# Column-strip modulation between the projections, and prompt attention in pairs of heads

### What is the reference?

```python
def ada_mod(c, w_ada, b_ada):                       # 9 condition rows: 8 samples and the prompt
    m = jax.nn.silu(c) @ w_ada + b_ada              # [9, 1024] @ [1024, 6144]
    return jnp.split(m[:, None, :], 6, axis=-1)

def band_attention(q, k, v, q_pos, k_pos, k_valid, rel_bias):
    s = jnp.einsum('nqhd,nkhd->nhqk', q, k) * (HEAD_DIM ** -0.5)       # HEAD_DIM 64, 8 heads
    s = s + rel_bias[:, rel][None]                                     # band of 576 keys
    s = jnp.where(k_valid[None, None, None, :], s, -1e30)
    p = jax.nn.softmax(s, axis=-1)
    return jnp.einsum('nhqk,nkhd->nqhd', p, v)

def trunk_layer(...):
    sh1, sc1, gt1, sh2, sc2, gt2 = ada_mod(c, w_ada, b_ada)
    h = rmsnorm(x, norm1_g) * (1 + sc1) + sh1
    q, k, v, cb, cc, cv, ga, gb = jnp.split(h @ w_in, IN_SPLITS, axis=-1)
    att = prompt_attention(q, k, v, rel_bias)       # 1024 prompt tokens; the samples use the caches
    conv_out, new_conv = short_conv(cb, cc, cv, conv_prev, conv_w, conv_b)
    mix = (sigmoid(ga) * (att @ w_pa) + sigmoid(gb) * (conv_out @ w_pb)) @ w_o
    x = x + gt1 * mix
    h2 = rmsnorm(x, norm2_g) * (1 + sc2) + sh2
    return x + gt2 * moe_ffn(h2, *route(h2, ...)), new_k, new_v, new_conv    # 32 experts, 2 per token
```

### What does the change do?

The stationary tile of the modulation is padded to 128x32, and four units of 512 columns are computed in four column strips of TensorE, each writing its own 32 partitions of one bank. The weights come in row blocks (1 MB: one k block, 2048 columns). The first third (shift and scale of norm 1) is computed before the norm; the 16 steps of the other two thirds stand one by one between projection groups 6 to 21. Q is projected tokens-first (one chunk of 384 tokens for all four blocks), between the norm tiles. In attention the two heads of a pair are issued together: scores from 64 rows each, values with the v tile stationary into 64 partitions each, so that the result comes out transposed. The normalisation is a transposed reciprocal; the scores are kept negated, so that the row minimum is the exp bias. The rings for S and PT are longer. GpSimd's zero-padded copies go. The second tile of old sample keys is loaded after attention instead of before.

```diff
...
-        qz = at("qz", [P, 2, 2, P], A(148.25))
-        S = at("S", [P, 2, BAND], X(0))
+        S = [at(f"S{j}", [P, BAND], X(2.5 * j) if j < 2 else RING + (24 + 2.5 * (j - 2)) * KB) for j in range(4)]
         Pr = at("Pr", [P, 2, BAND], X(5))
-        PT = at("PT", [P, 2, 5, P], X(10))
-        attt = at("attt", [P, 2, P], X(15))
+        PT = [at(f"PT{j}", [P, 5, P], X(10 + 2.5 * j) if j < 2 else RING + 29 * KB) for j in range(3)]
+        brow = at("brow", [P, 2, P], X(15))
+        scol = at("scol", [P, P], A(148.25))
...
+
+        def ada_rows(a, kt):
+            return w_ada2[:, kt, a * 2048:(a + 1) * 2048].rearrange("p (g n) -> p g n", g=4)
+
+        def ada_strip(g):
+            return slice(32 * g, 32 * g + SEQS + 1)
+
+        FIRST_IN = [16 * 4, 16 * 3, 16]
+        LATE = [(a, kt) for a in range(1, AG) for kt in range(KT)]
...
+                sp.wait_ge(s["unit_used"], UV + 4)
                 old_keys(0)
-                old_keys(1)
                 sp.wait_ge(s["v_out"], 32)
                 sp.wait_ge(s["s_attc"], HP * NPT)
+                old_keys(1)
                 for q in range(SEQS):
...
+                sp.dma_start(aring[kt][:], ada_rows(0, kt)).then_inc(s[f"ada_in{0 if kt < 4 else 1 if kt < 7 else 2}"], 16)
+
+            def late_rows(j0, j1):
+                for j in range(j0, j1):
+                    wait(sp, s["ada_used"], j)
+                    sp.dma_start(alate[j % 2][:], ada_rows(*LATE[j])).then_inc(late_in(j)[0], 16)
+
+            LATE_AT = {6: (0, 5), 7: (5, 6), 8: (6, 7), 9: (7, 8), 10: (8, 11), 11: (11, 14), 12: (14, 16)}
...
-                if u == UK + 2:
-                    for r in range(3):
-                        sp.wait_ge(s[f"mod_out{r}"], MOD_OUT[r])
+                if u == 6:
+                    sp.wait_ge(s["n1_tr"], NT)
+                    sp.wait_ge(s["n1_lo"], NT)
+                if u in LATE_AT:
+                    late_rows(*LATE_AT[u])
+                if u == UCC:
+                    sp.wait_ge(s["mod_out"], MOD_OUT)
...
+            pool.wait_ge(s["ada_in0"], FIRST_IN[0])
+            for t in range(2):
                 x_rows(t)
...
             pool.dma_start(relin[:], rel_bias[0]).then_inc(s["rel_in"], 16)
+            pool.wait_ge(s["ada_in2"], FIRST_IN[2])
+            for t in range(2, 4):
+                x_rows(t)
...
-                pool.wait_ge(s[f"mod_out{r}"], MOD_OUT[r])
+            pool.wait_ge(s["mod_out"], MOD_OUT)
 
...
+            act.wait_ge(s["mods1"], 16 * 5)
+            biases(1, 2)
+
+            def modulation_out(a):
+                act.wait_ge(s["mod_sb"], a + 1)
+                for g in range(4):
+                    u = 4 * a + g
+                    act.dma_start(mod_d[:, u * 512:(u + 1) * 512], modc[ada_strip(g), a, :]).then_inc(s["mod_out"], 16)
...
+            for t in range(3):
+                rows_high(t)
+                square_root(t + 2)
+                weights_high_to(t + 1)
+
             g = 0
-            for what in range(2):
+            for c0, cn in TOKCH:
                 for m in range(HP):
-                    for c0, cn in TOKCH:
-                        if c0 == 0:
-                            weights_high_to(4 * what + m + 3)
-                        act.wait_ge(s["gemm"], g + 1)
-                        src = ps[:, 4 + g % 4, 0:cn]
-                        if what == 0:
-                            nc.scalar.mul(qT[:, m, c0:c0 + cn], src, HD ** -0.5).then_inc(s["gev_qk"], 1)
-                        else:
-                            for t0, tn, sample in parts(c0, cn):
-                                dst = kTs[:, m, t0 - NP_TOK:t0 - NP_TOK + tn] if sample else kT[:, m, t0:t0 + tn]
-                                nc.scalar.copy(dst, src[:, t0 - c0:t0 - c0 + tn]).then_inc(s["gev_qk"], 1)
-                        g += 1
+                    t = g + 3
+                    if t < NT:
+                        rows_high(t)
+                    if t + 2 < NT:
+                        square_root(t + 2)
+                    if g < 3:
+                        weights_high_to(g + 4)
+                    act.wait_ge(s["gemm"], g + 1)
+                    nc.scalar.mul(qT[:, m, c0:c0 + cn], ps[:, 4 + g % 4, 0:cn], -HD ** -0.5).then_inc(s["gev_qk"], 1)
+                    g += 1
+            for m in range(HP):
+                for c0, cn in TOKCH:
+                    if c0 == 0:
+                        weights_high_to(UK + m + 3)
+                    act.wait_ge(s["gemm"], g + 1)
+                    src = ps[:, 4 + g % 4, 0:cn]
+                    for t0, tn, sample in parts(c0, cn):
+                        dst = kTs[:, m, t0 - NP_TOK:t0 - NP_TOK + tn] if sample else kT[:, m, t0:t0 + tn]
+                        nc.scalar.copy(dst, src[:, t0 - c0:t0 - c0 + tn]).then_inc(s["gev_qk"], 1)
+                    if g == 15:
+                        modulation_out(1)
+                    g += 1
+            modulation_out(2)
             weights_high_to(UV + 4)
+            act.wait_ge(s["rel_out"], 32)
             for i in range(5):
                 act.wait_ge(s["gemm"], g + 1)
                 if i >= 2:
                     act.wait_ge(s["kk_out"], 16 * (i - 1))
                 nc.scalar.copy(kk[:, i % 2, :], ps[:, 4 + g % 4, :]).then_inc(s["gev_kout"], 1)
                 g += 1
-            act.wait_ge(s["rel_out"], 16)
-            for r in range(3):
-                act.wait_ge(s[f"mod_out{r}"], MOD_OUT[r])
+            act.wait_ge(s["mod_out"], MOD_OUT)
...
                 act.wait_ge(s["s_sb"], a + 1)
                 wait(act, s["s_pt"], a - 1)
                 c0 = P * (4 - min(a // 2 % NPT, 4))
-                nc.scalar.activation(Pr[:, a % 2, c0:BAND], S[:, a % 2, c0:BAND], ACT.Exp,
-                                     bias=negmax[:, a:a + 1], accum_out=rowsum[:, a:a + 1]
+                nc.scalar.activation(Pr[:, a % 2, c0:BAND], S[a % 4][:, c0:BAND], ACT.Exp,
+                                     scale=-1.0, bias=negmax[:, a:a + 1], accum_out=rowsum[:, a:a + 1]
                                      ).then_inc(s["s_p"], 1)
 
             def prob_cols(a):
                 act.wait_ge(s["s_pt"], a + 1)
-                wait(act, s["s_pv"], a - 1)
+                wait(act, s["s_pv"], a // 2 - (a % 2 == 0))
                 j0 = 4 - min(a // 2 % NPT, 4)
-                nc.scalar.copy(PT[:, a % 2, j0:5, :],
+                nc.scalar.copy(PT[a % 3][:, j0:5, :],
                                bank(4, 2)[:, j0 * P:BAND].rearrange("p (j c) -> p j c", c=P)
                                ).then_inc(s["s_ptc"], 1)
 
             exp_rows(0)
+            exp_rows(1)
             for a in range(NA):
-                if a + 1 < NA:
-                    exp_rows(a + 1)
                 prob_cols(a)
+                if a + 2 < NA:
+                    exp_rows(a + 2)
...
                 c0 = P * (4 - min(i, 4))
                 dve.wait_ge(s["s_scores"], a + 1)
-                wait(dve, s["s_p"], a - 1)
-                link(V.tensor_tensor_reduce(out=S[:, a % 2, c0:BAND], in0=bank(2 * (a % 2), 2)[:, c0:BAND],
-                                            in1=bias[:, h, c0:BAND], scale=1.0, scalar=-3e38,
-                                            op0=ALU.add, op1=ALU.max, accum_out=rowmax[:, a:a + 1]))
-                V.tensor_scalar(negmax[:, a:a + 1], rowmax[:, a:a + 1], -1.0, None, ALU.mult
-                                ).then_inc(s["s_sb"], 1)
-
-            def normed(pair):
+                wait(dve, s["s_p"], a - 3)
+                V.tensor_tensor_reduce(out=S[a % 4][:, c0:BAND], in0=bank(2 * (a % 2), 2)[:, c0:BAND],
+                                       in1=bias[:, h, c0:BAND], scale=1.0, scalar=3e38,
+                                       op0=ALU.add, op1=ALU.min, accum_out=negmax[:, a:a + 1]).then_inc(s["s_sb"], 1)
+
+            def inverse(pair):
                 a = 2 * pair
-                dve.wait_ge(s["s_pv"], a + 2)
-                wait(dve, s["s_att"], pair - 1)
-                link(V.reciprocal(rinv[:, a:a + 2], rowsum[:, a:a + 2]))
-                V.tensor_tensor(attt[:, pair % 2, :].rearrange("p (h d) -> p h d", h=2),
-                                ps[:, 6, 0:P].rearrange("p (h d) -> p h d", h=2),
-                                rinv[:, a:a + 2].unsqueeze(2).to_broadcast([P, 2, HD]), ALU.mult
-                                ).then_inc(s["s_at"], 1)
+                dve.wait_ge(s["s_p"], a + 2)
+                V.reciprocal(brow[:, pair % 2, :].rearrange("p (h d) -> p h d", h=2),
+                             rowsum[:, a:a + 2].unsqueeze(2).to_broadcast([P, 2, HD])).then_inc(s["s_b"], 1)
 
             def att_cols(pair):
                 i, hp = pair % NPT, pair // NPT
-                dve.wait_ge(s["s_att"], pair + 1)
-                V.tensor_copy(qT[:, hp, i * P:(i + 1) * P], ps[:, 7, 0:P]).then_inc(s["s_attc"], 1)
-
+                dve.wait_ge(s["s_pv"], pair + 1)
+                wait(dve, s["s_attc"], pair)
```

(240 more changed lines are left out.)

148 lines of the change are left out of this document (50 added, 98 removed).

### What did one profiled run look like?

The page is one execution under the profiler, slowest core; times in us unless marked ns, Lnnn a source line. Parts: engine busy times, 40 slices in busy tenths (PEclk is TensorE's granted clock), DMA queues, the critical chain, the costliest instruction groups (busy, mean ns, idle before and its releaser), DMA issues.

```text
span 1778.5 us, 22983 instructions
## 1 busy us (share of the span) xinstructions
PE 1648.2 (93%) x8755; PEld 1382.0 (78%) x8755; DVE 951.6 (54%) x1112; ACT 749.7 (42%) x869; POOL 171.6 (10%) x324
## 2 busy tenths in 40 slices
PE   6999999999899899999998994499999999999967
PEld 1249987887699899999996883388888888888843
DVE  0361102554402732222224566588989898989847
ACT  1132214664311121111112222177878777877743
POOL 2007201110000000000000000100000000000012
PEclk9999999999899999999998997699999999999988
DMA  9787312003711101121125424499999999999946
GB/s 340 273 255 250 105 57 77 1 1 121 256 46 48 37 29 54 50 84 55 54 65 199 138 95 166 145 362 419 417 413 411 414 416 414 414 414 409 407 174 269
DMA packets 136924, 371.39 MB, mean 209 GB/s; under 512 B 10211, under 2 KB 68619, under 8 KB 112146
## 3 DMA queue, kind: packets, MB, share of 16 engines
q1 hardware_dynamic: 113440, 289.92, 43.1%
q0 software_dynamic: 18496, 62.95, 10.0%
q10 hardware_dynamic: 4914, 17.49, 2.4%
HBM read 327.63 MB, written 47.91 MB: 211 GB/s over the span
## 4 chain that ended last, share of the span: by engine, by line
PE 88%; DVE 6%; DMA 3%; issue 1%; ACT 1%; POOL 0%; SPq 0%; ACTq 0%; DVEq 0%; PEldq 0%; POOLq 0%
PE ps L1562 23%; PE ps L1564 22%; PE ps L1563 22%; PE ps L1545 5%; PE ps L1689 3%; PE ps L1670 2%; PE ps L1882 2%; PE ps L1679 1%; PE ps L1832 1%; PE ps L1671 1%; PE ps L1723 1%; DMA bada<-in_b_ada_dram 1%; PE ps L1925 1%; DVE Y L1240 1%; PE ps L1757 1%
## 5 line engine op out<-in xcount | busy, mean ns | idle before, releaser
L1074 DVE TENSOR_TENSOR mlo<-mraw,mhi 128x2048 fp32r<-128x2048 f32 x192 | 429.5, 2285 | 8.6 <-ACT mhi L909 7.7
L909 ACT CAST mhi<-mraw 128x2048 fp32r<-128x2048 f32 x192 | 357.3, 1913 | 26.1 <-DMA mraw<-in_w_e_down_dram 22.7
L1562 PE MATMUL ps<-hTh,ring_r 128*128 128x384 f32 x864 | 292.1, 338 | 9.0 <-DVE Y L1247 3.9
L1564 PE MATMUL ps<-hTh,ring_r 128*128 128x384 f32 x864 | 291.1, 337 | 0.0
L1563 PE MATMUL ps<-hTl,ring_r 128*128 128x384 f32 x864 | 291.0, 337 | 0.0
L1562 PE MATMUL ps<-mhi,xTh 128*128 128x512 f32 x512 | 204.4, 399 | 3.6 <-DVE xTl L1074 2.4
L1564 PE MATMUL ps<-mhi,xTl 128*128 128x512 f32 x512 | 201.0, 393 | 0.0
L1563 PE MATMUL ps<-mlo,xTh 128*128 128x512 f32 x512 | 200.9, 392 | 0.0
L1562 PEld LDWEIGHTS ps<-hTh,ring_r 128*128 128x128 f32 x864 | 164.1, 190 | 10.4 <-DVE Y L1247 4.6
L1563 PEld LDWEIGHTS ps<-hTl,ring_r 128*128 128x128 f32 x864 | 164.3, 190 | 0.0
L1564 PEld LDWEIGHTS ps<-hTh,ring_r 128*128 128x128 f32 x864 | 164.0, 190 | 0.0
(11 more groups left out here) (304 smaller groups left out, 2479.9 us busy)
## 6 DMA issues: line engine op xcount, KB each, us to landing
mraw<-in_w_e_gate_dram SPq DMA_DIRECT2D x64, 1024.0 KB
mraw<-in_w_e_up_dram SPq DMA_DIRECT2D x64, 1024.0 KB
mraw<-in_w_e_down_dram SPq DMA_DIRECT2D x64, 1024.0 KB, 7.1
aring<-in_w_ada_dram SPq DMA_DIRECT2D x24, 1024.0 KB
ring_f<-in_w_in_dram SPq DMA_DIRECT2D x80, 256.0 KB, 4.3
y_d<-yy ACTq DMA_DIRECT2D x32, 512.0 KB, 7.8
y_d<-zrow POOLq DMA_DIRECT2D x68, 128.0 KB, 2.1
kc<-in_cache_attn_k_dram SPq DMA_DIRECT2D x8, 1024.0 KB, 8.2
```

What stands on the lines that cost most here:

```text
L909: nc.scalar.copy(mhi[j][:], mraw[j][:]).then_inc(s["gu_hi" if j < 4 else "d_hi"], 1)
L1074: V.tensor_tensor(out, value, high.bitcast(F32), ALU.subtract).then_inc(sig, 1)
L1562: mm(out, xh, wh, start=start, stop=False)
L1564: return mm(out, xl, wh, start=False, stop=stop)
```

### How fast was the old version?

| | |
|---|---|
| device time, median of 3 | 1777.55 us (1776.75 to 1778.39) |
| profiled execution | 1780.17 us, span 1778.5 us |
| granted TensorE clock, mean | 0.963 of full speed |
| busy | PE 1648.2 us (93%), PEld 1382.0, DVE 951.6, ACT 749.7, POOL 171.6 |
| share of the chain that ended last | PE 88%, DVE 6%, DMA 3% |
| moved by DMA | 10 to 25 us: 329 GB/s; 25 to 50 us: 380 GB/s |
| projection pace, 150 to 175 us | 146 matmuls of 384 columns, PE busy 25.00 us; a group is 24 |
| V projection pace, 240 to 280 us | 46 matmuls of 512 columns in 10 us, PE busy 10.00 us; a group is 24, and there are nine |
| one norm tile | 8 matmuls, 1.02 us; norm ops of a tile on DVE 1.28 + 1.22 us, rest 1.21 us |
| GpSimd | issues the first bias load at 134.8 us and the first zero store at 142.4 us |
| one attention step of full width, PE | scores 0.91 + 0.22, transposes 0.55, values 1.06 us; 0.12 more for each pair |

### Did it help?

Run time went down by 1.3%.

The changed kernel takes 1754.3 us (1753.67 to 1755.09) against 1777.6 us: ratio 0.9869, interval 0.9856 to 0.9881. The two profiled executions span 1778.5 and 1753.0 us.

| stage | before, us | after, us | difference |
|---|---|---|---|
| until the first attention score | 0 to 287.0 | 0 to 289.1 | +2.1 |
| prompt attention | 141.3 | 112.9 | -28.4 |
| sample attention | 53.7 | 55.8 | +2.1 |
| conv branch to the end | 1296.5 | 1295.2 | -1.3 |

A forecast was written before the change was run, and what follows sets the result against it. TensorE was taken to set the pace in modulation and attention, with ScalarE becoming attention's limit after the change. Sum: 1777.5 - 6.5 (earlier attention start) - 38 (attention) + 3 (sample attention) = 1736 us, range 1716 to 1756.

The forecast's parts named there:

- Both large terms: The forecast's two savings: 6.5 us from an earlier attention start, 38 us from prompt attention itself.
- Most of the modulation's gain is given back by GpSimd's order: Before V: GpSimd waits for modulation rows, then issues bias loads and 68 zero stores (47 us); TensorE idles some 50 us.
- Attention starts near 280 us: Start of prompt attention: V goes on near 236 us, eight groups of 5.24 us follow; 6 or 7 us earlier than before.
- The modulation rows were expected at 178.5 us: End of K near 176 us, after 24 groups of 4.11 us and 16 strip steps; last modulation rows written by 178.5.
- V was counted at full clock: V projection after the wait: from near 236 us, eight groups of 5.24 us each.
- Attention takes about 103 us, with ScalarE as the limit: Prompt attention: ScalarE needs 3.42 us a full pair, about 92 us over 32 pairs, about 103 with waits; saves 38 us.
- the 3.4: Prompt attention: TensorE's time for a full pair, two heads side by side, falls from 5.6 to about 3.4 us.
- ScalarE's 92: Prompt attention: ScalarE's work over all 32 pairs, narrower ones included, about 92 us before waits.
- Heads and strips run side by side: Modulation and attention: four strip matmuls take 0.99 us together; scores and values of two heads run side by side.
- about 24 was counted: Modulation: 24 strip steps cost about 24 us of TensorE where 83.6 us stood.
- Sample attention pays 3 us for the later key tile: Sample attention: waits about 3 us more, since the second key tile is loaded later.

### Why was the prediction right in its main point and wrong in two sizes and one limit?

The forecast was 1736 us, range 1716 to 1756; measured 1754.3. Right in direction and inside the range, 1.7 us from its upper end: of 41.5 us forecast, 23.3 came. Both large terms erred the same way, by 9 and by 10 us, and that the range still held is in part its width. The chances (0.94 faster, 0.02 the same) don't say at what difference a time counts as the same; if that is 2%, the measured 1.3% is "the same".

**Main cause.** The whole gain is prompt attention in pairs of heads: with that half of the change alone the kernel took 1746.3 us against about 1779 for the kernel before on that chip (ratio 0.9822), and attention fell from 141.3 to between 111 and 113 us. Modulation in strips removes 60 us of TensorE work (89.4 to 28.9 us) and gives nothing, as GpSimd's 68 zero stores now start only when the last modulation rows are written (186 us; before they ran under the early projections), end at 238 us, and the stores of the new keys, and with them V, stand behind them: TensorE waits 46.5 us once. With the strips alone the kernel took 1785.9 us, 0.4% slower than before; with the zero stores moved behind the key stores it took 1717.4 us, and with the key stores first of all 1709.7 us (ratio 0.9603), where attention starts at 244.4 us instead of 289.1. The rest of the 60 us goes to longer waits ahead of the first projection groups, 13.5 us for the first weight blocks (7.1 for the first loads before) and 12.1 us for norm tiles (2.4 before), and to half the clock behind such waits.

**Most of the modulation's gain is given back by GpSimd's order: right, and it was all of it.** Forecast was an idle TensorE of some 50 us and an attention start only 6 to 7 us earlier. The wait was 46.5 us. It came out of reading what was not in the diff: the order of one engine's program around a wait that the change moves.

**Attention starts near 280 us: wrong by 9 us,** 289.1 measured, so a gain of 6.5 us became a loss of 2.1. The mis-sized terms:
- The modulation rows were expected at 178.5 us and came at 186.0. A projection group with a strip step behind it took 5.38 us where 4.11 + 1.00 was counted; 16 times 0.27 us is 4.3 us. The first groups ran at 1.2 GHz (0.32 us a matmul instead of 0.17) from 52.6 to 56.2 and from 87.2 to 90.4 us, each time right after TensorE had waited.
- V was counted at full clock. After its 46.5 us wait TensorE's granted clock was 0.50 from 240 to 245 us and 0.76 from 245 to 250; a V matmul took 0.43 us instead of 0.23, twelve of them, some 2.5 us.

**Attention takes about 103 us, with ScalarE as the limit: wrong,** it took 112.9 us, and TensorE is the limit. In a full pair (two heads of one query tile against 640 keys) ScalarE's exp, row sums and copies were as counted (two times 832 + 191 + 692 ns, 3.43 us), but TensorE's work was 4.02 us and not 3.4: scores 1.28 and products with v 1.24 (about 1.1 each is what the 3.4 leaves for them), the transposed reciprocal 0.26 (0.12), transposes 0.69 and 0.55 (0.55 each). What was left out is the change between tile shapes: each time TensorE goes from one shape (64 rows, 64 columns, whole array) to another, the first operation is 0.14 to 0.21 us longer. The scores show it too: they take 0.85, 1.07 and 1.28 us for 384, 512 and 640 keys, 0.21 for each 128, so another 0.21 us belongs to no keys. Four changes in a full pair are the missing 0.6 us; 16 full pairs make some 10 us (an estimate). Another 2.9 us is the granted clock, 0.67 and 0.64 from 290 to 300 us, where attention starts with short waits. The forecast had put 11 us of waits on top of ScalarE's 92, so these terms and its 103 don't add up one by one. With the normalisation taken out, attention behind its first head pair, where the clock was full in all the kernels compared, fell by 0.10 us a pair, and the next transposes grew from 0.55 to 0.71 us; with the row sums taken out, 0.19 us of ScalarE's work in each of the 64 steps, the same stretch fell by 0.2 of 78.3 us, so ScalarE does not pace it. That the cost belongs to the change of shape fits the Trainium skill, TensorEngine Tiling (Array Packing), Key Properties: "Changing tiling mode (not just tile) drains the TensorE". This trace agrees, with 0.14 to 0.21 us a change; no run changed the order of the shapes to take a change away.

**Heads and strips run side by side: right.** Four strip matmuls of 512 columns take 1.00 us together: the 16 late steps are 17.0 us of TensorE's time for the work of eight units of 6.97 us. The first eight steps took 11.9 us, so all 24 came to 28.9 us where about 24 was counted. The Trainium skill, TensorE: Matmul & The Clock Gate, Part 3, says that such tiles overlap; here both heads' scores take 1.28 us where one head took 1.13.

**Sample attention pays 3 us for the later key tile: near in size, but not for that reason.** It took 2.1 us longer in this pair of traces. TensorE waited 1.2 us for the tile; the transposes behind that wait ran at a granted clock of 0.66 and took 3.53 us instead of 1.97. With the pairs of heads alone, and the tile loaded just as late, the clock stayed full and the stage took 53.3 us, where the kernel before took 53.7. So the size was luck.

**Left out:** the pairs no longer need GpSimd's padded copies of q, and that ends a 3.3 us wait ahead of the first score (283.7 us with the pairs alone, 287.0 before). In the whole change it hides 3.3 us more of what the strips cost.

**Open:** why the first key store takes 8 to 13 us to land when it leaves at 189 to 194 us, and 2.3 us when it leaves at 239 us. A copy of 2 MB of modulation rows and weight loads are issued from 2 to 8 us before it in the slow cases, and the queues then move 279 to 386 GB/s; no run separates them.

### What carries over to other kernels?

When a change moves the signal that another engine waits for, read all that stands behind that wait in its program: cheap stores that were hidden can hold back the one that matters. Here two moves of unchanged work were worth 2.7% on top of a change worth 1.3%. Count TensorE's small packed matmuls with the cost of each change of tile shape; whether an order with fewer changes is faster here was not tried. And when two kernels are compared by one stage, look at the granted clock of the stage first: here it was worth up to 2.9 us of 112.9, more than the whole effect of the work that was taken from ScalarE.

### What did the runs show of the hardware?

- A change of tile shape costs TensorE 0.14 to 0.21 us at full clock, paid by the next operation, whichever it is.
- A reciprocal of 128x128 took VectorE 948 ns, where a copy of 128x128 from PSUM took 245 ns; it stayed off the path.
- After 46.5 us of waiting TensorE went on at a granted clock of 0.50 for some five us. Attention, the same work for TensorE, started in one kernel at 0.64 to 0.67 for ten us and in another at 1.00, which was 2.9 us.
- A store of 256 KB of the keys landed in 2.3 us when it stood behind the zero stores, in 13.1 us behind six loads of 320 KB, a copy of 2 MB and weight loads, and in 8.4 us behind the copy and the weight loads alone.
